# A two-layer attention and mixture-of-experts trunk: weight loads of the first layer put in another order on the load queue, and small tables moved to another queue

**Trace summary.** The page is one execution under the profiler, slowest core; times in us unless marked ns, Lnnn a source line. Parts: engine busy times, 40 slices in busy tenths (PEclk is TensorE's granted clock), DMA queues, the critical chain, the costliest instruction groups (busy, mean ns, idle before and its releaser), DMA issues.

```text
span 1347.6 us, 17226 instructions
## 1 busy us (share of the span) xinstructions
PE 1108.0 (82%) x6664; PEld 619.8 (46%) x6664; DVE 440.0 (33%) x1034; ACT 253.6 (19%) x572; POOL 0.4 (0%) x5
## 2 busy tenths in 40 slices
PE   5999889998788778777669889899778878777776
PEld 4886577453233324333237468745333433323332
DVE  1397755221112122111137866523111112111213
ACT  1122513111101011011022472311011101110100
POOL 0000000000000000000000000000000000000000
PEclk9998899998899999989889999899989979988989
DMA  9996978899999999999977756579999999999995
GB/s 349 388 406 257 386 268 333 353 425 422 424 425 424 423 424 424 425 424 423 423 285 278 281 188 237 232 312 402 423 424 424 424 424 423 424 425 423 424 423 211
DMA packets 99914, 502.26 MB, mean 373 GB/s; under 512 B 11865, under 2 KB 37366, under 8 KB 44534
## 3 DMA queue, kind: packets, MB, share of 16 engines
q1 hardware_dynamic: 99366, 500.92, 91.1%
q10 hardware_dynamic: 464, 0.20, 0.1%
HBM read 500.04 MB, written 1.05 MB: 372 GB/s over the span
## 4 chain that ended last, share of the span: by engine, by line
SPq 42%; PE 34%; DMA 11%; DVE 6%; issue 4%; ACT 2%; DVEq 0%; ACTq 0%
SPq L598 39%; PE bank L733 28%; DMA w_gu<-in_moe_w_gate_up 10%; SPq L687 3%; PE bank L1116 2%; PE bank L736 2%; DMA ring<-in_ada_w 2%; PE bank L951 1%; ACT p_sb L1352 1%; PE bank L1097 1%; DVE s_sb L1626 0%; DVE x L1849 0%; DVE y_lo L1798 0%; DVE junk L1848 0%; DVE q_sb L1986 0%
## 5 line engine op out<-in xcount | busy, mean ns | idle before, releaser
L733 PE MATMUL bank<-w_gu,ring 128*32 128x512 f32 (+1 forms) x1088 | 343.3, 702 | 81.9 <-DMA w_gu<-in_moe_w_gate_up 56.1
L733 PEld LDWEIGHTS bank<-w_gu,ring 128*32 128x32 f32 (+1 forms) x1088 | 90.4, 135 | 218.5 <-issue 218.5
L733 PE MATMUL bank<-ring 128*32 128x512 f32 (+1 forms) x384 | 166.0, 703 | 22.5 <-DMA w_gu<-in_moe_w_gate_up 22.5
L1781 DVE TENSOR_TENSOR hh<-sg,bank 128x256 f32<-128x256 f32 x44 | 27.5, 624 | 429.5 <-ACT sg L1383 429.5
L733 PE MATMUL bank<-w_gu_x,ring 128*32 128x512 f32 (+1 forms) x320 | 143.5, 665 | 25.6 <-DMA w_gu<-in_moe_w_gate_up 21.3
L733 PE MATMUL bank<-w_gu,hhT 128*32 128x512 f32 (+1 forms) x576 | 147.2, 599 | 1.6 <-DMA w_gu<-in_moe_w_down 1.6
L1798 DVE SCALAR_TENSOR_TENSOR y_lo<-bank,w_slot,y_hi 128x512 fp32r<-128x512 f32 x88 | 62.0, 746 | 176.9 <-ACT y_hi L1275 176.9
L733 PE MATMUL bank<-w_dn,ring 128*32 128x512 f32 x240 | 97.1, 763 | 24.1 <-DMA w_gu<-in_moe_w_gate_up 10.6
L1383 ACT ACTIVATE sg<-bank 128x256 f32<-128x256 f32 x44 | 17.0, 385 | 507.7 <-PE bank L733 507.7
L733 PE MATMUL bank<-sel,h_hi 128*128 128x256 f32 x352 | 87.8, 289 | 0.0
L733 PE MATMUL bank<-sel,h_lo 128*128 128x256 f32 x352 | 84.2, 279 | 0.0
(11 more groups left out here) (291 smaller groups left out, 1579.6 us busy)
## 6 DMA issues: line engine op xcount, KB each, us to landing
w_gu<-in_moe_w_gate_up SPq DMA_DIRECT2D x126, 1024.0 KB, 25.9
w_gu<-in_moe_w_down SPq DMA_DIRECT2D x68, 1024.0 KB, 26.2
ring<-in_moe_w_gate_up SPq DMA_DIRECT2D x44, 1024.0 KB, 26.7
w_gu_x<-in_moe_w_gate_up SPq DMA_DIRECT2D x38, 1024.0 KB, 25.3
ring<-in_ada_w SPq DMA_DIRECT2D x36, 1024.0 KB, 10.2
w_dn<-in_moe_w_gate_up SPq DMA_DIRECT2D x30, 1024.0 KB, 25.8
ring<-in_moe_w_down SPq DMA_DIRECT2D x16, 1024.0 KB, 25.9
w_dn<-in_moe_w_down SPq DMA_DIRECT2D x14, 1024.0 KB, 26.8
```

The costliest lines, as they stand in the source:

```text
L733: return nc.tensor.matmul(o, a, b, start=first, stop=last)
L1781: v.tensor_tensor(hh[:, :].rearrange("s (f p) -> s p f", f=FE // P), sg[:, :].rearrange("s (p f) -> s p f", f=FE // P), bank[b][:, FE:2 * ...
```

**Starting point.**

| | before |
|---|---|
| time, median of 3 runs | 1347.84 us (1341.96 to 1349.44) |
| profiled execution | 1349.44 us, its span 1347.6 us |
| granted TensorE clock, mean | 0.933 |
| busy: TensorE, VectorE, ScalarE | 82%, 33%, 19% |
| read from HBM | 500.04 MB, 372 GB/s over the span |
| chain that ended last | SyncE's queue 42%, TensorE 34%, DMA 11%, VectorE 6% |

**Reference program.**

```python
cond = jax.nn.silu(c)
for l in range(DEPTH):
    mod = cond @ ada_w[l] + ada_b[l]                 # (1024) x (1024 x 6144)
    sh1, sc1, g1, sh2, sc2, g2 = [m[:, None, :] for m in jnp.split(mod, 6, axis=-1)]
    if l == n_a:
        k_sh, v_sh = shared_kv(x, c, pos, kv_ada_w, kv_ada_b, kv_norm_g, kv_w_down, ...)
    h = rms_norm(x, norm1_g[l]) * (1.0 + sc1) + sh1
    if l < n_a:
        y = dilated_attention(h, pos, a_w_qkv[l], a_q_norm[l], a_k_norm[l], a_w_o[l])
    else:
        y = mla_attention(h, k_sh, v_sh, pos, b_w_dq[j], b_q_latent_norm[j], b_w_uq[j], ...)
    x = x + g1 * y
    h = rms_norm(x, norm2_g[l]) * (1.0 + sc2) + sh2
    x = x + g2 * moe_ffn(h, moe_w_router[l], moe_router_bias[l], moe_w_gate_up[l],
                         moe_w_down[l], moe_shared_gate_up[l], moe_shared_down[l])
```

**Patch.** The numbers of the chunks change: `sgu(0, 0)` and `sgu(0, 1)` stand before `ada(3, 7)`, and the two narrow latent chunks before `kvd(1, 0)`. In SyncE's program the first six early unit loads now come after chunk 20 of the ring (the fifth of group 6) and ahead of chunks 21 to 28, where they stood after chunk 28 and among the next ones; the last two come after `ada(3, 7)`. The router's weights, its bias rows and two gain rows (five loads into `router_in`) go from SyncE's queue to ScalarE's, in its loop over the query, key and value blocks at c = 1. By its new number `ada(3, 7)` takes the slot that `wo(0, 2)` used, where before it took that of `ada(3, 3)`.

```diff
             if l == 1:
...
-                chunk(("kvd", 1, 0), kvd[:, :, 0:KVR], KT, KVR)
                 chunk(("kvd", 1, 1), kvd[:, :, KVR:KVR + ROPE], KT, ROPE)
                 chunk(("dq", 1, 1), dq[:, :, 256:QR], KT, QR - 256)
+                chunk(("kvd", 1, 0), kvd[:, :, 0:KVR], KT, KVR)
                 chunk(("dq", 1, 0), dq[:, :, 0:256], KT, 256)
...
             if l == 0:
                 ada_chunks(g, 3, 5)
                 wo_chunk(2)
-                ada_chunks(g, 5, KT)
+                ada_chunks(g, 5, 7)
                 sgu_chunks()
+                ada_chunks(g, 7, KT)
...
                     sp.wait_ge(sem("xT_ps"), 4)
                     wo_last_load(0)
-                    load_chunks(order[9:number[("wo", 0, 1)] + 1])
+                    done = number[("ada", 6, KT - 1)] + 1
+                    load_chunks(order[9:21])
                     fixed_loads(0, EARLY_UNITS[0:2])
                     sp.wait_ge(sem("qkv_ps"), 8)
                     fixed_loads(0, EARLY_UNITS[2:4])
-                    load_chunks(order[number[("ada", 3, 3)]:number[("ada", 3, 6)] + 1])
                     sp.wait_ge(sem("qkv_ps"), 10)
                     fixed_loads(0, EARLY_UNITS[4:6])
-                    load_chunks([("ada", 3, 7)])
-                    sp.dma_start(w_router[:, :, :, :].rearrange("p l k e -> p (l k) e"),
-                                 t["moe_w_router"].rearrange("l (k p) e -> p (l k) e", p=P)).then_inc(sem("router_in"), 16)
-                    for n in range(2):
-                        sp.dma_start(bias_row[:, n, :], t["moe_router_bias"][n:n + 1, :].broadcast_to([P, E]))\
-                          .then_inc(sem("router_in"), 16)
...
-                    load_chunks([("sgu", 0, 0)])
-                    sp.wait_ge(sem("qkv_ps"), 12)
+                    load_chunks(order[21:done])
+                    load_chunks(order[done:cut[0]])
                     fixed_loads(0, EARLY_UNITS[6:8])
-                    load_chunks([("sgu", 0, 1)])
                     done = cut[0]
...
+                if c == 1:
+                    act.dma_start(w_router[:, :, :, :].rearrange("p l k e -> p (l k) e"),
+                                  t["moe_w_router"].rearrange("l (k p) e -> p (l k) e", p=P)).then_inc(sem("router_in"), 16)
+                    for n in range(2):
+                        act.dma_start(bias_row[:, n, :], t["moe_router_bias"][n:n + 1, :].broadcast_to([P, E]))\
+                           .then_inc(sem("router_in"), 16)
...
```

More of the change, by code:

```diff
@@ L476, in build @@
         for l in range(2):
-            a, b = (ring_of(number[("sgu", l, j)]) for j in range(2))
-            free = [r for r in range(RING) if r not in (a, b)]
+            a = ring_of(number[("sgu", l, 0)])
+            assert a + 1 < RING
+            free = [r for r in range(RING) if r not in (a, a + 1)]
             halves = [w[:, h * KT // 2:(h + 1) * KT // 2, :].rearrange("p k n -> p (k n)") for w in w_gu_0 + w_gu_1 for h in range(2)]
             unit_at.append(halves + [w_gu_x[:, h, :] for h in range(2)] + [w.rearrange("p f n -> p (f n)") for w in w_dn_0]
-                           + [xn[:, :, :].rearrange("p t n -> p (t n)"), ring[:, free[0], :], ring[:, a, :], ring[:, b, :],
+                           + [xn[:, :, :].rearrange("p t n -> p (t n)"), ring[:, free[0], :], ring[:, a, :], ring[:, a + 1, :],
                               hT[:, :, :].rearrange("p k n -> p (k n)")])
@@ L485, in build @@
                 xg_rings = free[1:]
-                unit_of_ring = {free[0]: 13, a: 14, b: 15}
+                unit_of_ring = {free[0]: 13, a: 14, a + 1: 15}
         ADA_4_UNIT = (11, 8, 9, 0, 1, 2, 3, 10)
@@ L609, in _ @@
             order = [c[0] for c in chunks]
-            cut = [number[("kvd", 1, 0)], len(order)]
+            cut = [number[("kvd", 1, 1)], len(order)]
             done = 0
@@ L650, in _ @@
                     fixed_loads(0, EARLY_UNITS[2:4])
-                    load_chunks(order[number[("ada", 3, 3)]:number[("ada", 3, 6)] + 1])
                     sp.wait_ge(sem("qkv_ps"), 10)
                     fixed_loads(0, EARLY_UNITS[4:6])
-                    load_chunks([("ada", 3, 7)])
-                    sp.dma_start(w_router[:, :, :, :].rearrange("p l k e -> p (l k) e"),
-                                 t["moe_w_router"].rearrange("l (k p) e -> p (l k) e", p=P)).then_inc(sem("router_in"), 16)
-                    for n in range(2):
-                        sp.dma_start(bias_row[:, n, :], t["moe_router_bias"][n:n + 1, :].broadcast_to([P, E]))\
-                          .then_inc(sem("router_in"), 16)
-                    sp.dma_start(ropeg[:, 0, :], t["b_q_norm"][0:1, HD:QK].broadcast_to([P, ROPE])).then_inc(sem("router_in"), 16)
-                    sp.dma_start(ropeg[:, 1, :], t["kv_k_norm"].rearrange("(a n) -> a n", a=1)[:, HD:QK].broadcast_to([P, ROPE]))\
-                      .then_inc(sem("router_in"), 16)
-                    load_chunks([("sgu", 0, 0)])
-                    sp.wait_ge(sem("qkv_ps"), 12)
+                    load_chunks(order[21:done])
+                    load_chunks(order[done:cut[0]])
                     fixed_loads(0, EARLY_UNITS[6:8])
-                    load_chunks([("sgu", 0, 1)])
                     done = cut[0]
@@ L1430, in _ @@
                         .then_inc(sem("srt"), 1)
+                if c == 1:
[4 more added lines that the diff above has]
+                           .then_inc(sem("router_in"), 16)
+                    act.dma_start(ropeg[:, 0, :], t["b_q_norm"][0:1, HD:QK].broadcast_to([P, ROPE])).then_inc(sem("router_in"), 16)
+                    act.dma_start(ropeg[:, 1, :], t["kv_k_norm"].rearrange("(a n) -> a n", a=1)[:, HD:QK].broadcast_to([P, ROPE]))\
+                       .then_inc(sem("router_in"), 16)
                 if c >= 4:
```

**Forecast.** It took TensorE and VectorE to set the pace before layer 0's router, with `ada(3, 7)` the chain's only transfer, and DMA to limit the expert streams. Sum: 1347.8 - 1.3, about 1346.5 us; range 1339 to 1352.

**Outcome.** The edit cost 0.69% of the run time.

| | before | after |
|---|---|---|
| time, median of 7 runs each | 1346.32 us (1339.40 to 1349.44) | 1354.78 us (1352.32 to 1358.08) |
| ratio to before, 95% interval | | 1.0069 (1.0046 to 1.0093) |
| span of the profiled execution | 1347.6 us | 1354.1 us |
| granted TensorE clock, mean | 0.933 | 0.924 |

The change cost 8 to 9 us. The ratios here are estimates over all runs with their 95% intervals; they differ a little from the quotients of the medians. On the page of the changed kernel, the shares of the chain that ended last by engine have one that was 0% before: ScalarE's queue (ACTq).

A forecast was written before the change was run, and what follows sets the result against it.

The forecast's parts named there:

- SyncE's bias issues: Before the router of layer 0: 10.22 us of issuing on SyncE, said to lie behind `ada(3, 7)` and off the path.
- The way to slower that it named: Tables' small pieces in full DMA, 60 to 100 us: late condition chunks stall TensorE some 6 us, 1353 us; slower 0.14.
- The 1.3 us of gain: Before layer 0's router: last condition met at 197.2 us by the fourth block, not near 198.45 by `ada(3, 7)`'s sum.
- The last condition chunk: `ada(3, 7)`, before layer 0's router: waits for `wo(0, 2)`, issued at 190.1 us, lands near 194 instead of 196.09.
- The mis-sized term: Transfer of `ada(3, 7)`: issued at 190.1, landing near 194 us, behind only two or three chunks of 2.5 us.
- the fourth block: Output projection's fourth column block: ends near 197.2 us, after `ada(3, 7)`'s sum near 196.4, becoming the last condition.
- The early units: Six units, 6 MB, about 15 us at 424 GB/s, move into the stretch before the router where DMA is half idle.
- The expert streams: From 300 to 655 us: limited by DMA at 424 GB/s, moving the same bytes after the change.
- not multiplied: Behind layer 0's router: whatever the stretch before it gains or loses should reach the end once.

**Why the prediction was wrong.**

**The main cause.** The change moved five table loads from SyncE's queue to ScalarE's, and there ScalarE itself had to issue them in the middle of the projection of queries, keys and values. The first is 512 KB of router weights in rows of 256 bytes, and the small ones behind it could not be issued at once. ScalarE was held from 61.4 to 75.4 us, VectorE waited 11.5 us for its squares and TensorE 6.7 us for what follows from them. Behind that wait TensorE ran at a granted clock of 0.76 (1.00 before): the next block was slower by 2.1 us and the short product ahead of it by 0.5 us, and 0.7 us more went in a wait for a sum of VectorE. Up to the attention that made 10.2 us. With the five loads alone moved and everything else as before the kernel took 1351.40 us, ratio 1.0066 (1.0030 to 1.0102); the whole change measured 1.0069 (1.0046 to 1.0093). With the loads put back on SyncE's queue and the rest of the change kept, the ratio was 1.0010 (0.9987 to 1.0033).

**The step that failed: issuing was taken as free off SyncE.** The prediction saw that SyncE's bias issues took 10.22 us and called them off the path. On SyncE they were. Its sum had no term for the five issues on ScalarE, as it did not ask what such microseconds would do on the engine that gets them: SyncE only issues, but ScalarE computes, and its squares are what VectorE and TensorE wait for. The same row, 10.22 us for two loads of 32 KB, already told that an issue can hold its engine for long. Three runs show that the hold comes from what stands ahead in the same queue: the two loads of the router's bias rows took 9.22 us to issue behind the router's weights on ScalarE's queue, 0.83 us ahead of them on that queue, and 0.85 us on SyncE's queue without them. That it is the many rows of the router's weights, and not their 512 KB, was not tried by itself.

The Trainium skill's page "DMA: Bandwidth & Descriptors", section "Issuing engines are not separate DMA queues", says that starting transfers from several engines only saves the sequencer's time to start them, "which is usually small relative to the DMA itself". The trace agrees for the first of the five loads (0.39 us to issue the router's weights, which landed 16.7 us after their issue began) and differs for those behind it: the next, 32 KB, took 6.93 us to issue.

**The way to slower that it named was real as a wait, and not the cause.** It expected the tables' small pieces, in a stretch of full DMA, to make condition chunks late and stall TensorE by some 6 us, for 1353 us. In the changed kernel TensorE did stand still for 6.7 us, but for ScalarE's squares and not for a chunk. With the router's weights alone on ScalarE's queue, TensorE did wait 2.2 us for the sum of a late chunk, yet the time was that of before, ratio 1.0014 (0.9990 to 1.0038). So it was by luck that 6 us and 1353 us came close to the measured 6.7 us and 1354.78 us, and the range, up to 1352 us, did not contain the 1353 us that the prediction itself named.

**The 1.3 us of gain did not come.** The last condition chunk was to be issued at 190.1 us, some 21 us after the output projection starts, and to land about 25 us after that start, since less would stand ahead of it. The issue came as said, 21.0 us after the start; the landing came 27.8 us after it, where it had been 27.1 us before. The mis-sized term is the transfer: 6.8 us from issue to landing instead of about 4. So the sum of this chunk, and not the fourth block, stayed the last condition: it ended 30.2 us after the start, 0.7 us later than before. Three transfers of 1 MB stood ahead of it, issued within the 7 us before, and were priced at 424 GB/s; the stretch from 184 to 200 us moved 323 GB/s at a DMA share of 0.94. Two of the three are the shared expert's chunks, which are read in rows of 1 KB; that their row size is the reason was not tested.

**What held.** The early units filled the stretch where DMA had been half idle (410 GB/s against 209), and no run shows that this brought anything: before, too, TensorE's first product with one of them, at 232.3 us, had no wait for a load. The expert streams kept their 424 GB/s, and what was lost before the router was not multiplied behind it: the first load by the router's order was issued 10.0 us later than before, and the span ended 6.5 us later. (The profiled execution of the changed kernel came 2.2 us earlier than that of before to the block of the projection from which the 10.2 us are counted, so that its loss from there to this load is 12.2 us.)

**What stays open.** The new order of the loads by itself measured 1.0010 (0.9987 to 1.0033). With the four small tables also on ScalarE's queue it measured 1.0037 (1.0018 to 1.0057), although no wait of TensorE stands against those tables in the trace. The two intervals overlap, so the new order may cost anything from nothing to some 0.3%; the traces of these two runs show about 0.5 us more in the attention and 0.5 us more behind it, and the rest was not found. The 3.0 us that the changed kernel lost between the start of the output projection and the first load by the router's order go with a granted clock of 0.90 over this stretch (0.95 before): the last block of the shared expert took 5.32 us instead of 3.72 us. They stood again, at the same clock, in the changed kernel with the router's weights issued last of the five. They were not there, at 0.95, when the tables alone were moved, or when the five loads or the router's weights alone were put back on SyncE's queue. So they came only with the new order and the router's weights on ScalarE's queue together; why is open.

**What to carry to other kernels.**

A load that is moved to another engine's queue takes its issue time with it: look up what the issue took in the timeline, not only the transfer, and ask what waits for that engine there. Put small loads ahead of one with many small rows, so that nothing issues behind it (here that cut ScalarE's hold from 14.0 to 3.4 us, but did not bring back the whole loss); give such a load to an engine that owes nobody a result. Filling idle DMA is worth only what the consumers of those bytes were waiting for.

**What the runs showed of the hardware.**

The attention of layer 0 ran faster where TensorE had waited in the projection ahead of it, each time in one profiled execution. In three kernels TensorE had no wait of over a microsecond in the projection: the kernel before, and the changed kernel with the five table loads, or the router's weights alone, put back on SyncE's queue. There the attention took 45.3 to 45.8 us, and the granted clock over it was 0.85; the window of before:

```profile
124.00:169.00 45.00, 37.30 (x292) 21.82 (x289) 35.55 (x137) 27.20 (x95) 0.00 (x0) 0.85 0.75 294
```

With the router's weights alone moved, where TensorE had waited 2.22 us in the projection, it took 43.07 us:

```profile
126.00:169.00 43.00, 34.49 (x293) 20.13 (x293) 35.45 (x137) 27.44 (x95) 0.00 (x0) 0.92 0.75 293
```

The clock of 0.92 stands again with the tables moved and nothing else (43.08 us), behind a wait of 6.81 us. So in these two some 2.2 us of TensorE's wait came back in the stretch behind it. With the router's weights issued last of the five, behind a wait of 2.37 us, it was 3.3 us at a clock of 0.96. In the changed kernel, behind a wait of 6.73 us, only 1.05 us came back at a clock of 0.88; there TensorE waited 0.7 us inside the attention for a load of the ring:

```profile
132.00:176.00 44.00, 35.80 (x293) 20.62 (x290) 35.43 (x137) 27.23 (x95) 0.00 (x0) 0.88 0.89 352
```

What sets the clock there was not tried.
